# One projection group cut by output columns, and its first block issued in four pieces between the attention heads

**Trace summary.** How to read it: one execution, slowest core, us unless ns; L and a number is a source line. 1 busy time by engine, 2 the same in 40 slices (tenths; PEclk the granted TensorE clock), 3 DMA queues, 4 the chain that set the end, 5 groups by cost and what they waited for, 6 DMA issues and landing times.

```text
span 2472.3 us, 36686 instructions
## 1 busy us (share of the span) xinstructions
PE 2416.7 (98%) x16259; PEld 2376.2 (96%) x16259; DVE 1187.2 (48%) x895; ACT 802.5 (32%) x690; POOL 139.6 (6%) x61
## 2 busy tenths in 40 slices
PE   7999999999999999999999989999999999999998
PEld 5999999999999999989899779999999999999998
DVE  6444444444444447455584237444444444444445
ACT  3322322232223224343433334322322332223223
POOL 2000000000000001000000001000000000000001
PEclk9999999999999999999999899999999999999999
DMA  5444444444444444525243114444444444444441
GB/s 195 154 148 143 150 153 152 143 146 152 153 147 144 150 153 149 169 79 184 70 148 126 51 47 141 151 142 150 153 153 145 145 152 153 150 143 149 153 153 60
DMA packets 178896, 345.98 MB, mean 140 GB/s; under 512 B 10383, under 2 KB 17046, under 8 KB 178518
## 3 DMA queue, kind: packets, MB, share of 16 engines
q1 hardware_dynamic: 175942, 337.11, 40.9%
q0 software_dynamic: 2160, 7.60, 0.9%
q10 hardware_dynamic: 736, 0.41, 0.1%
HBM read 339.45 MB, written 5.65 MB: 140 GB/s over the span
## 4 chain that ended last, share of the span: by engine, by line
PE 94%; DVE 4%; ACT 1%; DMA 0%; issue 0%; SPq 0%; DVEq 0%; ACTq 0%
PE ps L1222 30%; PE ps L1224 30%; PE ps L1223 30%; DVE mov_lo L835 2%; DVE w_lo L818 1%; ACT work L636 0%; PE ps L1298 0%; DMA work<-in_x_sample 0%; PE ps L1602 0%; PE ps L1617 0%; PE ps L1258 0%; PE ps L1614 0%; PE ps L1578 0%; PE ps L1451 0%; PE ps L1586 0%
## 5 line engine op out<-in xcount | busy, mean ns | idle before, releaser
L1222 PE MATMUL ps<-mov_hi,w_hi 128*128 128x320 f32 x3568 | 1107.2, 310 | 9.6 <-DVE w_lo L818 8.5
L1223 PE MATMUL ps<-mov_lo,w_hi 128*128 128x320 f32 x3568 | 1103.4, 309 | 0.0
L1224 PE MATMUL ps<-mov_hi,w_lo 128*128 128x320 f32 x3568 | 1103.3, 309 | 0.0
L818 DVE TENSOR_TENSOR w_lo<-raw,w_hi 128x2048 fp32r<-128x2048 f32 x313 | 717.4, 2292 | 744.9 <-ACT w_hi L505 744.8
L505 ACT CAST w_hi<-raw 128x2048 fp32r<-128x2048 f32 x313 | 596.7, 1906 | 1425.7 <-PE ps L1224 1425.6
L1222 PEld LDWEIGHTS ps<-mov_hi,w_hi 128*128 128x128 f32 x3568 | 670.6, 188 | 12.8 <-issue 10.2
L1223 PEld LDWEIGHTS ps<-mov_lo,w_hi 128*128 128x128 f32 x3568 | 670.7, 188 | 0.5
L1224 PEld LDWEIGHTS ps<-mov_hi,w_lo 128*128 128x128 f32 x3568 | 670.6, 188 | 0.0
L1222 PE MATMUL ps<-h_hi,w_hi 128*128 128x320 f32 x1488 | 462.4, 311 | 4.7 <-DVE h_lo L907 4.7
L1223 PE MATMUL ps<-h_lo,w_hi 128*128 128x320 f32 x1488 | 462.1, 311 | 0.0
L1224 PE MATMUL ps<-h_hi,w_lo 128*128 128x320 f32 x1488 | 462.0, 310 | 0.0
(11 more groups left out here) (199 smaller groups left out, 787.8 us busy)
## 6 DMA issues: line engine op xcount, KB each, us to landing
raw<-in_ffn_w_gate SPq DMA_DIRECT2D x88, 1024.0 KB, 5.0
raw<-in_ffn_w_up SPq DMA_DIRECT2D x88, 1024.0 KB, 5.0
raw<-in_ffn_w_down SPq DMA_DIRECT2D x88, 1024.0 KB, 5.0
raw<-in_w_in SPq DMA_DIRECT2D x28, 1024.0 KB, 5.2
raw<-in_w_out SPq DMA_DIRECT2D x16, 1024.0 KB, 5.1
raw<-in_mla_w_uq SPq DMA_DIRECT2D x12, 256.0 KB, 4.0
raw<-in_w_in SPq DMA_DIRECT2D x4, 640.0 KB, 4.0
work<-in_x_prompt SPq DMA_DIRECT2D x2, 1024.0 KB, 6.5
```

Source lines behind the costliest of these rows:

```text
L818: dve.tensor_tensor(w_lo[:, n % SPLIT_SLOTS, :], raw[:, n % RAW_SLOTS, :], w_hi[:, n % SPLIT_SLOTS, :].bitcast(F32), ALU.subtract).then_in ...
L1222: pe.matmul(out, w[0], x[0], start=first, stop=False)
L1223: pe.matmul(out, w[0], x[1], start=False, stop=False)
L1224: return pe.matmul(out, w[1], x[0], start=False, stop=last)
```

**Old kernel.**

- time, median of 3 runs: 2474.5 us (2468.34 to 2477.76)
- profiled execution: 2474.09 us, its span 2472.3 us
- TensorE matmul busy: 2416.7 us, 98% of the span
- VectorE / ScalarE busy: 1187.2 us (48%) / 802.5 us (32%)
- chain that ended last: PE 94%, DVE 4%, ACT 1%
- loads of w_in, 1024 KB each: 28, 5.2 us from issue to landing
- loads of w_uq, 256 KB each: 12, 4.0 us from issue to landing

**Reference program.**

```python
x = x + 0.5 * swiglu(rmsnorm(x), ffn1)
z = rmsnorm(x) @ w_in            # (320, 2048) @ (2048, 3904): q | k | v | c_q | c_kv | k_rope
# differential attention, 8 heads of 128, each two softmaxes over halves of 64
a = softmax(q1 @ k1.T * scale + bias) - lam * softmax(q2 @ k2.T * scale + bias)
out_da = rmsnorm(a @ v)          # prompt: its own 256 keys; sample: 512 past + 64 new keys
out_mla = latent_attention(...)  # 8 more heads
x = x + concat(out_da, out_mla) @ w_out
x = x + 0.5 * swiglu(rmsnorm(x), ffn2)
y = rmsnorm(x)
```

**Change tried.** Groups 3 and 6 are cut into four blocks of 2048 rows by 128 columns instead of 512 by 512. Such a block fills one PSUM bank alone. The first block writes the fourth bank of the half, which the scores no longer use: the sample's 64 new keys move to the end of the first bank. Its 48 matmuls are issued in four pieces of 12, one in each head ahead of the values product, and no longer in one piece ahead of the last head. VectorE adds the bias of the sample's keys in two instructions instead of one, and ScalarE takes the exponentials of the last head before it copies the transposed probabilities of the third. The loads of these blocks read rows of 512 bytes instead of 2048.

```diff
--- before.py
+++ after.py
@@ -101,6 +101,7 @@
 
 Z_COLS = [0, 1024, 2048, 512, 1536, 2560, 3072, 3584]
 Z_WIDTH = [UC] * 7 + [KVL + ROPE]
+Z_TILE = [3, 0, 1, 2]
 
 
 W_ALL = 15488
@@ -365,7 +366,16 @@
 
             def z_loads(z):
                 for q in range(4):
-                    load(U_Z + 4 * z + q, 0, block_of(w_in, UC * q, Z_COLS[z], Z_WIDTH[z]), Z_WIDTH[z])
+                    n = U_Z + 4 * z + q
+                    if z in (3, 6):
+
+                        sp.wait_ge(lo_done, n - RAW_SLOTS + 1)
+                        c = Z_COLS[z] + P * Z_TILE[q]
+                        sp.dma_start(raw[:, n % RAW_SLOTS, :].rearrange("p (k c) -> p k c", k=KT),
+                                     w_in[0, :, c:c + P].rearrange("(k p) c -> p k c", p=P)
+                                     ).then_inc(raw_in[n % RAW_SLOTS], 16)
+                    else:
+                        load(n, 0, block_of(w_in, UC * q, Z_COLS[z], Z_WIDTH[z]), Z_WIDTH[z])
 
             for z in range(8):
                 z_loads(z)
@@ -685,11 +695,9 @@
                 h0 = HB * hf
                 for h in range(h0, h0 + HB):
 
-                    if h + 2 < h0 + HB:
+                    if h + 1 < h0 + HB:
                         da_exps(h + 1)
                     da_copy(h)
-                    if h + 2 == h0 + HB:
-                        da_exps(h + 1)
                     if h == h0:
 
                         next_hi(U_Z + 4 * (3 * hf + 3))
@@ -1001,8 +1009,10 @@
                     dve.wait_ge(at_ready, h - 1)
                 dve.scalar_tensor_tensor(wk3(p, 2, PH), over(tab[:, C_DIST:C_DIST + PH], 2), s8,
                                          ps[:, b:b + 2, 0:PH], ALU.mult, ALU.add)
-                dve.scalar_tensor_tensor(wk(p + 768, KEYS), tab[:, C_DISTS:C_DISTS + KEYS], s8,
-                                         score_seg(768, KEYS, b), ALU.mult, ALU.add).then_inc(biased, 1)
+                dve.scalar_tensor_tensor(wk(p + 768, PAST), tab[:, C_DISTS:C_DISTS + PAST], s8,
+                                         ps[:, b + 2, :], ALU.mult, ALU.add)
+                dve.scalar_tensor_tensor(wk(p + 768 + PAST, DEC), tab[:, C_DISTS + PAST:C_DISTS + KEYS], s8,
+                                         ps[:, b, PH:PH + DEC], ALU.mult, ALU.add).then_inc(biased, 1)
                 dve.wait_ge(biased, h + 1)
                 maxes(h, wk3(p, 2, PH), wk(p + 2 * PH, KEYS), DA_SCALE)
 
@@ -1315,6 +1325,18 @@
             pe.wait_ge(x_copied, 4)
             ffn(0, 0, 0)
 
+            def z_tile(z, q, k0, k1):
+
+                n = U_Z + 4 * z + q
+                if k0 == 0:
+                    pe.wait_ge(lo_done, n + 1)
+                out = bank4(GR_Z + z)[:, Z_TILE[q], :]
+                for k in range(k0, k1):
+                    w = (w_hi[:, n % SPLIT_SLOTS, P * k:P * k + P], w_lo[:, n % SPLIT_SLOTS, P * k:P * k + P])
+                    ins = triple(out, w, (mov_hi[:, k, :], mov_lo[:, k, :]), k == 0, k == KT - 1)
+                if k1 == KT:
+                    ins.then_inc(unit_used, 1)
+
             def z_unit(z, q):
                 g = GR_Z + z
                 if z == 0:
@@ -1329,7 +1351,10 @@
                 if z in (4, 7) and q == 0:
 
                     pe.wait_ge(n_mean, z // 3)
-                unit(U_Z + 4 * z + q, 0, g, 0, mov(q), q == 0, q == 3, 4 if z < 7 else 3)
+                if z in (3, 6):
+                    z_tile(z, q, 0, KT)
+                else:
+                    unit(U_Z + 4 * z + q, 0, g, 0, mov(q), q == 0, q == 3, 4 if z < 7 else 3)
                 if z == 1 and q == 0:
 
                     pe.wait_ge(drained, GR_Z + 1)
@@ -1397,7 +1422,7 @@
                     hh, b = h % HB, scores_half(hf)
                     qd = wk(D_QD + P * hh, P)
                     pe.matmul(ps[:, b + 2, :], qd, wk(D_CKT + PAST * hh, PAST), start=True, stop=True)
-                    pe.matmul(ps[:, b + 3, 0:DEC], qd, wk(D_KT + T * hh + SEQ, DEC), start=True, stop=True)
+                    pe.matmul(ps[:, b, PH:PH + DEC], qd, wk(D_KT + T * hh + SEQ, DEC), start=True, stop=True)
                     for at, rows, keys in ((0, slice(P, SEQ), SEQ), (SEQ, slice(0, P), P)):
                         for half in range(2):
                             d = slice(HALF * half, HALF * half + HALF)
@@ -1460,14 +1485,12 @@
                 pe.wait_ge(drained, GR_Z + 3 * hf + 3)
                 turn_tokens(10 * hf + 7, D_VT)
                 for h in range(h0, h0 + HB):
-                    if h == h0 + HB - 1:
-
-                        pe.wait_ge(biased, h + 1)
-                        z_unit(3 * hf + 3, 0)
                     da_transpose(h)
                     if h + 2 < h0 + HB:
                         da_scores(h + 2)
+                    z_tile(3 * hf + 3, 0, 4 * (h - h0), 4 * (h - h0) + 4)
                     da_values(h)
+                pe.wait_ge(biased, h0 + HB)
             z_group(6, 1)
             z_group(7)
```

**Forecast.** TensorE was taken as the bound where the change acts; 8.2 us of stops less 1.2 for steps and 0.6 for waits gave 6.4 us less, so 2468 us, 8 in 10 between 2460 and 2475.

**Effect.** The edit hardly moved the run time (-0.21%).

The change takes 2465.59 us (median of 20 runs, 2461.99 to 2473.13), the kernel before 2473.14 us (20 runs, 2467.67 to 2477.76). The ratio is 0.9979 (95% interval 0.9970 to 0.9988), so 5.2 us less, between 3.0 and 7.4. It takes in all the runs and lies near the ratio of the means (2471.42 and 2466.05 us); the medians lie 7.5 us apart, since the runs of the kernel before fall into two groups, nine at 2467.67 to 2470.01 us and eleven at 2473.05 to 2477.76 us. The profiled execution took 2463.44 us, its span 2461.6 us, which is 10.7 us under the span shown of before.

A forecast was written before the change was run, and what follows sets the result against it.

The forecast's parts named there:

- The main cause: Latent-free heads' values products: eight TensorE stops, released by ScalarE's copies, sum to 8.2 us and go with a quarter issued ahead.
- The steps between kinds of matmul: Between heads' and projection's matmuls: about 0.1 us going in, as much assumed going out; six more pieces cost about 1.2 us.
- The last head and the third head's copy: Last head's diagonals ready near 1211.4, TensorE at its transposes near 1213; third head's later copy may leave 0.3 us wait per half.
- The 0.6 us of wait: Third head's copy, ending after the last head's exponentials: perhaps 0.3 us of wait per half, 0.6 us in the sum.
- The loads: Weight loads in rows of 512 bytes: more packets, but even at four times 4.0 us, 16 us each, landing before use.
- The feared 2480 us: Rival: small rows land late, TensorE waits some 6 us for weights in each group, time 2480 us; no separate chance given.
- the sum: Whole kernel: 8.2 us of stops less 1.2 for steps and 0.6 for copy waits, so 6.4 us less, 0.26%.

**Why the prediction was right, and where it was not.**

**The main cause held.** The prediction said that TensorE's eight stops ahead of the heads' values, 8.2 us, were all there was to win, and that a quarter of the projection block ahead of each values product would cover them. The stops are gone from the trace, and the two stretches of heads are 41.84 and 41.81 us before, 37.64 and 37.59 us after: 8.4 us less. With the block issued whole again and ScalarE's order of before, all else of the change kept, the stops were back at 8.5 us, the stretches at 41.96 and 41.91 us, and the kernel took 2474.19 us, 1.0009 of before (0.9997 to 1.0021). With the order alone put back the stops ahead of the values stayed away, and the stretch in which the clock held took 38.65 us: most of the gain is the pieces'.

**The steps between kinds of matmul: mis-sized.** The prediction charged 1.2 us for going in and out of the six added pieces, 0.1 us each way. Going in does cost 0.1 us (1189.81 to 1190.06, where the next is 0.15). Going out costs nothing where the copies are ready: 0.15 us from the last piece's matmul at 1191.53 to the values at 1191.68. And a removed stop gives back 0.1 us of its own, because the first values after a stop are slower to the next start (0.54 us, 1195.48 to 1196.02, against 0.43 us, 1191.68 to 1192.11). The two about cancel. A stop also costs some 0.07 us more than its idle row says, which counts from the modelled end of the matmuls ahead: behind the scores' last group, a row of 0.92 us, the next matmul can start after 0.85 us (1188.96 to 1189.81). So the heads gained 8.4 us, where the stops less these steps would have been 7.0.

**The last head and the third head's copy.** The last head's diagonals were expected to be in time without the 7.15 us unit ahead of them. They were, with 1.4 us to spare: ready at 1207.38, TensorE there at 1208.74. Counted from the stretch's V transposes this is where the prediction had both, 1211.5 and 1212.9 by the times of the kernel before, against 1211.4 and 1213. That hangs on ScalarE's new order. With the copy again ahead of the last exponentials, TensorE waited 1.15 us there in each half. The 0.6 us of wait that the prediction expected in exchange was not seen as a wait: the third head's copies ended at 1206.64 and its values began at 1206.69, 0.05 us late and at the price of the 0.1 us that a stop costs.

**The loads.** In rows of 512 bytes the queue's share between 1030 and 1045 us rose from 48.4% to 54.3% and the landing of a block from 5.8 to 6.5 us, with no wait for them. The feared 2480 us did not come.

**What the sum left out: the clock behind stops elsewhere.** The forecast was 6.4 us off the whole time; the ratio gives 5.2 (3.0 to 7.4), the heads alone 8.4. That 6.4 came so near is partly luck: it was 2 us short for the heads, and it had nothing for the clock, which took some of the gain back. The step that failed is this silent one, that all work outside the heads takes as long as it did. TensorE's clock falls to half after some stops, and how long it stays there differs from execution to execution. In the latent attention it was 23.8 us in the profiled execution before and 17.0 us after, which alone added 2 us to the difference of those two profiles. The time follows the clock: of the 20 runs of the change, ten with a mean granted clock of 0.996 took 2461.99 to 2464.77 us, eight with 0.993 took 2466.41 to 2470.08 us, one with 0.992 took 2471.77 us and one with 0.990 2473.13 us.

Sorted by that clock, the gain shows in whole times too. Of the 37 runs of the kernel before that were taken beside the experiments, one had 0.996 and took 2471.28 us, and three had 0.993 and took 2476.59 to 2477.92 us. The change at these clocks took 2463.5 and 2467.7 us on average, 7.8 and 9.5 us less. But eight of those 37 had 0.997 or 0.998 (2467.76 to 2468.76 us), and none of the change's 20 had more than 0.996.

With the latent stops filled by idle matmuls the clock stayed at 1.00 in that stage, the kernel before fell to 2465.58 us (ratio 0.9965), and the filled change was at 2459.05 us. Up to the last transposes of that stage the profiles of this pair lie 8.41 us apart, so nothing of the gain had been lost over 226 us of unchanged work. Of the whole they differ by 6.5 us in medians; in the profiled execution of the filled change 2.24 us were lost later, with the clock low behind a stop of 2.35 us and in the tail.

So the main cause is shown: the filled stops are worth 8.4 us, and what the whole time shows of them depends on the clock. Why the change's runs got none of the highest clocks stays open. Chance is unlikely: of the 33 runs of the change and of the two kernels that add idle matmuls to it ahead of the latent attention or behind it, none had more than 0.996, against eight of the 37 of the kernel before. The later stops may fall less well when they are reached 8 us earlier, but that is not shown: those two kernels, which were to decide it, had some 17 us of idle matmuls in place of 8.6 and did not.

The Trainium skill, "TensorE: Matmul & The Clock Gate", in "What's actually happening" of Part 1, says that the activity is judged in windows that run freely and do not start with the kernel, so that the same kernel spends a different number of matmuls at half speed from run to run. The traces agree as far as they go: with ScalarE's order put back, the same stop of 1.15 us left the clock at 1.00 in one half of the kernel and was followed by 0.53 and 0.61 over two stretches of 4 us in the other.

**What to carry to other kernels.**

A stop of TensorE that waits for a copy on another engine can be filled with a slice of independent work a little longer than the stop (here 1.9 us against at most 1.5); what makes the slice possible is an output that fits one free PSUM bank, here by cutting a group by columns and moving 64 columns of scores. When work that covered one wait is spread over others, look at the wait that it covered: here only the swapped order on ScalarE kept the last head's diagonals on time. Judge such a gain by marks in the trace on both sides of the place, and not by the whole time alone, whose spread here was larger than the gain.

**What the runs showed of the hardware that was not expected.**

- TensorE's clock fell to half behind stops of only 1.15 and 2.35 us, at some times and not at others: the 2.35 us stop in the second feed-forward block left it at 1.00 in the profile of the change and was followed by 0.79 over 8 us in that of the change with the latent stops filled. That a stop is the cause was tried only in the latent heads, where the clock held once the stops were filled.
- Matmuls that compute nothing made the kernel faster. Filling stops of 1.5 and 2.8 us in the latent heads of the kernel before left the work waiting just as long (11.40 us from the first pair's transposes to the second's, with and without) and took 8.6 us off the median, 2474.17 to 2465.58 us, and the runs drew together from 13.2 us apart (2468.40 to 2481.62) to 1.9 us.
- A plain f32 matmul of 128 by 320 took 0.53 us (16 of them 8.48 us) and left two records; the kernel's fp32r matmuls of that shape start every 0.15 us.
